# Expert layer: picked rows of 64 tokens gathered, dense passes for 448 tokens

### Which function is being tuned?

```python
def peer(h, w_pq, sub_keys, u_emb, v_emb):
    ...
    best, pos = lax.top_k(cand, PEER_TOPK)
    expert_idx = jnp.take_along_axis(cand_idx, pos, axis=-1)
    gate = jax.nn.softmax(best, axis=-1).astype(h.dtype)
    ...
        a = jax.nn.gelu(jnp.einsum("ced,cd->ce", u_emb[idx], hx), approximate=False)
        return jnp.einsum("ce,ced->cd", g * a, v_emb[idx])
```

### Which lines change?

The first 64 tokens leave both dense passes, the one-hot groups (112 groups of four tokens, not 128) and the stored tables. For these tokens the picked rows are gathered: partition t and partition 64 + t serve token t with 64 picks each, so that 64 steps with one gather of 128 rows (512 KB) make up each pass. GpSimd issues the gathers as indirect DMAs. VectorE multiplies the gathered `u` rows by the token's state and sums along the row (one instruction a step, spread over slots 48 to 125 of `u`), and adds gated `v` rows to a running sum (one a step, spread over slots 4 to 120 of `v`). TensorE transposes the state of the 64 tokens to rows at the start, and at the end adds the two halves into PSUM by a fold matrix. `peer_u` is passed in as a plain table beside the stream. Some semaphores and buffers are shared to make room; their renaming is left out here.

```diff
+LONE, ROWS_U, ROWS_V = 64, 4, 6
+SD, STEPS = S - LONE, S // 8
...
-    A = sb(m, "experts", [P, 2, 2, S])
+    A = sb(m, "experts", [P, 2, 2, SD])
...
+        v_rows = [sb(sc, f"v_row{x_}", [P, D]) for x_ in range(ROWS_V)]
...
+    u_rows = [row_0[:, :], gate_parts[:, 0:2, :].rearrange("p v s -> p (v s)"),
+              norm_sq[:, :, :].rearrange("p v s -> p (v s)"), norm_rs[:, :, :].rearrange("p v s -> p (v s)")]
...
-    GROUPS = S // WT
+    GROUPS = SD // WT
...
+    DOTS_FROM, SUMS_FROM, SUMS_TO = TURN + 12, 4, NKEY - TAIL - 4
+
+    def dots_after(j):
+
+        n = NKEY - 2 - DOTS_FROM
+        return range(*[max(0, min(STEPS, STEPS * (x - DOTS_FROM) // n)) for x in (j, j + 1)])
...
     def peer_pe(e):
...
+            ts = slice(LONE if kind == "u" else 0, S)
             for k in range(KT):
...
-                mm = product3(e, PS[:, i % 2, :], w2, k, (x2[0][:, k, :], x2[1][:, k, :]), k == 0, k == KT - 1)
+                mm = product3(e, PS[:, i % 2, ts], w2, k, (x2[0][:, k, ts], x2[1][:, k, ts]), k == 0, k == KT - 1)
             mm.then_inc(slot_done, 1)
+            if kind == "u" and j == TURN + 2:
+                e.wait_ge(r_h, R_ONCE + 1)
+                for k in range(KT):
+                    mm = e.transpose(PS[:, 2 + k // 4, k % 4 * P:(k % 4 + 1) * P], row_0[:, k * P:(k + 1) * P], ident)
+                mm.then_inc(r_turned, 1)
...
+            if len(js) > 1:
+                e.wait_ge(r_sum, R_MANY + STEPS)
+                for d in range(KT):
+                    e.matmul(PS[:, d, 0:LONE], row_sum[:, d * P:(d + 1) * P], fold[:, :], start=False, stop=False)
...
-                    mm = e.matmul(PS[:, d, :], w2[wv][:, d * P:(d + 1) * P], g_[xv],
+                    mm = e.matmul(PS[:, d, LONE:], w2[wv][:, d * P:(d + 1) * P], g_[xv],
...
     def peer_pool(e):
...
+        def u_row(s):
+            after(e, r_dot, R_MANY + s - ROWS_U + 1 if s >= ROWS_U else 0)
+            e.indirect_dma_start(u_rows[s % ROWS_U], None, a["peer_u"], pick(0, s)).then_inc(ru_in[s % ROWS_U], 16)
+
+        def v_row(s):
+            after(e, r_sum, R_MANY + s - ROWS_V + 1 if s >= ROWS_V else 0)
+            e.indirect_dma_start(v_rows[s % ROWS_V][:, :], None, experts_v, pick(1, s))\
+                .then_inc(rv_in[s % ROWS_V], 16)
+
+        for s in range(STEPS):
+            u_row(s)
+        e.wait_ge(r_dot, R_MANY + STEPS)
+        for b in range(2):
+            e.wait_ge(w_out[b], 64 * ((BLOCKS + 1 - b) // 2))
+        for s in range(ROWS_V):
+            v_row(s)
         e.wait_ge(s_lo, ORDINAL[n_v])
         for n in range(n_v, n_v + NKEY - 2):
             slot_lo(e, n)
+            for s in sums_after(n - n_v - 1):
+                if s + ROWS_V < STEPS:
+                    v_row(s + ROWS_V)
...
     def peer_dve(e):
...
+        key1, key2, gate = (T[0:LONE, x, 0, :] for x in range(3))
+        at = pick_at[0:LONE, :]
+        e.tensor_scalar(at, key2, float(NKEY), float(n_v * NKEY), ALU.mult, ALU.add)
...
+        for x in range(2):
+            ins = e.tensor_tensor(h_twice[:, :, x, :], Hh[:, :, 0:LONE].bitcast(F32), Lo[:, :, 0:LONE].bitcast(F32),
+                                  ALU.add)
+        ins.then_inc(r_h, 1)
...
-            ts = slice(WT * g, WT * g + WT)
+            ts = slice(LONE + WT * g, LONE + WT * g + WT)
...
+            for s in dots_after(n - n_v + NKEY):
+                e.wait_ge(r_rows, R_ONCE + 1)
+                e.wait_ge(ru_in[s % ROWS_U], 16 * (s // ROWS_U + 1))
+                e.scalar_tensor_tensor(out=u_rows[s % ROWS_U], in0=u_rows[s % ROWS_U], scalar=1.0, in1=h_rows[:, :],
+                                       op0=ALU.mult, op1=ALU.mult, accum_out=row_dot[:, s:s + 1]).then_inc(r_dot, 1)
...
+                for s in sums_after(j):
+                    e.drain()
+                    e.wait_ge(rv_in[s % ROWS_V], RV_IN[s % ROWS_V] + 16 * (s // ROWS_V + 1))
+                    if s == 0:
+                        e.tensor_scalar(row_sum[:, :], v_rows[0][:, :], row_gate[:, 0:1], None, ALU.mult)\
+                            .then_inc(r_sum, 1)
+                    else:
+                        e.scalar_tensor_tensor(out=row_sum[:, :], in0=v_rows[s % ROWS_V][:, :],
+                                               scalar=row_gate[:, s:s + 1], in1=row_sum[:, :], op0=ALU.mult,
+                                               op1=ALU.add).then_inc(r_sum, 1)
```

More of the change, by code:

```diff
@@ L134, in build @@
     norm_sq = sb(ctx, "norm_sq", [P, 2, S])
-    norm_r = sb(ctx, "norm_r", [P, S])
-    norm_r2 = sb(ctx, "norm_r2", [P, S])
+    norm_rs = sb(ctx, "norm_r", [P, 2, S])
+    norm_r, norm_r2 = norm_rs[:, 0, :], norm_rs[:, 1, :]
     gain12 = sb(ctx, "gain_product", [P, KT])
@@ L921, in build @@
     m = ExitStack()
+    BLOCKS = SD // WBLK
     keep(m, 2)
@@ L955, in build @@
     with ExitStack() as sc:
[L956 to L959, removed]
+        W_in = sb(sc, "gates_back", [P, 2, BLOCKS, 4, WBLK])
+        A_in = sb(sc, "experts_back", [P, 2, 2, SD])
+        GV = sb(sc, "gated", [P, GBUF, SD])
+        G_hi, G_lo = [sb(sc, "gated_" + x_, [P, GBUF, SD], F32R) for x_ in ("hi", "lo")]
+        v_rows = [sb(sc, f"v_row{x_}", [P, D]) for x_ in range(ROWS_V)]
+    with ExitStack() as sc:
+        sb(sc, "peer_before_rows", [P, 2 * NKEY * WBLK])
+        h_rows = sb(sc, "h_rows", [P, D])
+        row_0 = sb(sc, "u_row0", [P, D])
+        pick_tab, pick_tmp = [sb(sc, "pick_" + x_, [P, 3, STEPS]) for x_ in ("table", "second_half")]
+        pick_at = sb(sc, "pick_index", [P, 2 * STEPS])
+        row_dot, row_act, row_gate = [sb(sc, "row_" + x_, [P, STEPS]) for x_ in ("dot", "gelu", "gate")]
+        fold = sb(sc, "fold", [P, LONE])
     m.close()
+    u_rows = [row_0[:, :], gate_parts[:, 0:2, :].rearrange("p v s -> p (v s)"),
+              norm_sq[:, :, :].rearrange("p v s -> p (v s)"), norm_rs[:, :, :].rearrange("p v s -> p (v s)")]
+    h_twice = row_0[:, :].rearrange("p (k c t) -> p k c t", k=KT, c=2)
+    row_sum = h_rows
     g2 = T[:, 2, :, :].rearrange("p n (h k) -> p (n h) k", k=TOPK)
-    gate_row = norm_r
-    W_dram = nc.dram_tensor("gates_dram", (NKEY // 4, P, S // WBLK, 4, WBLK), F32, kind="Internal").ap()
-    A_dram = nc.dram_tensor("experts_dram", (NKEY // 2, P, 2, S), F32, kind="Internal").ap()
+    W_dram = nc.dram_tensor("gates_dram", (NKEY // 4, P, BLOCKS, 4, WBLK), F32, kind="Internal").ap()
+    A_dram = nc.dram_tensor("experts_dram", (NKEY // 2, P, 2, SD), F32, kind="Internal").ap()
     p_keys, p_ev, p_sc, p_top = sems("peer_", "keys", "evacuated", "scores", "top")
-    t_step, t_tt, t_tabT = sems("gate_", "softmax_step", "turned", "table_T")
+    t_step, t_tabT = sems("gate_", "softmax_step", "table_T")
+    t_tt, T_TURNED = k_rot, 3
     T_SHIFTED, T_EXP, T_TABLE = 1, 2, 3
@@ L973, in build @@
     a_in = [sem(f"experts_in{i}") for i in range(2)]
+    r_tab, r_h, r_turned, r_rows = ln_in, ln_mu, ln_mm, ln_root
+    R_ONCE = 1
+    r_dot, r_sum = ln_sq, ln_sum
+    R_MANY = KT
+    r_half, R_HALF = m1_pos, 16
+    rv_in = [sem(f"expert_row{x_}") for x_ in range(ROWS_V)]
+    ru_in, RV_IN = rv_in[:ROWS_U], [16 * (STEPS // ROWS_U) * (x_ < ROWS_U) for x_ in range(ROWS_V)]
     v_g, v_hi, v_lo, v_out, v_add = sems("v_", "gated", "gated_hi", "gated_lo", "out", "added")
     n_p, n_v = START["peer_heads"], START["peer_v"]
+    experts_v = a["stream"].rearrange("n p c -> (n p) c")
     BEFORE_V = []
@@ L994, in groups_after, with sums_after @@
         return range(GROUPS * (j - first) // n, GROUPS * (j - first + 1) // n)
+    DOTS_FROM, SUMS_FROM, SUMS_TO = TURN + 12, 4, NKEY - TAIL - 4
+    def dots_after(j):
+        n = NKEY - 2 - DOTS_FROM
+        return range(*[max(0, min(STEPS, STEPS * (x - DOTS_FROM) // n)) for x in (j, j + 1)])
+    def sums_after(j):
+        n = SUMS_TO - SUMS_FROM
+        return range(*[max(0, min(STEPS, STEPS * (x - SUMS_FROM) // n)) for x in (j, j + 1)])
     def peer_pe(e):
@@ L1041, in peer_pe @@
             turns = [(d, j) for d in banks for j in js]
+            if js[0] == 0:
+                e.wait_ge(r_rows, R_ONCE + 1)
[3 more added lines that the diff above has]
+                    e.matmul(PS[:, d, 0:LONE], row_sum[:, d * P:(d + 1) * P], fold[:, :], start=False, stop=False)
             if len(js) > 1:
@@ L1071, in first_u @@
             e.wait_ge(n_inv, 3 + j)
-            e.activation(A[:, 0, j, :], u_raw[:, j, :], ACT.Gelu).then_inc(p_ev, 1)
+            e.activation(A[:, 0, j, :], u_raw[:, j, LONE:], ACT.Gelu).then_inc(p_ev, 1)
         e.wait_ge(n_mm, 2 * KT)
@@ L1097, in peer_act @@
                     after(e, a_out[j // 2 % 2], 16 * (j // 4))
-                e.activation(A[:, j // 2 % 2, j % 2, :], PS[:, i % 2, :], ACT.Gelu).then_inc(p_ev, 1)
+                e.activation(A[:, j // 2 % 2, j % 2, :], PS[:, i % 2, LONE:], ACT.Gelu).then_inc(p_ev, 1)
             slot_hi(e, n_p + i + 2)
+            if kind == "u" and j == TURN:
+                e.wait_ge(r_tab, R_ONCE + 1)
```

(74 more changed lines are left out.)

### Where does the old version spend its time?

The page is one execution under the profiler, slowest core; times in us unless marked ns, Lnnn a source line. Parts: engine busy times, 40 slices in busy tenths (PEclk is TensorE's granted clock), DMA queues, the critical chain, the costliest instruction groups (busy, mean ns, idle before and its releaser), DMA issues.

```text
span 3474.6 us, 43049 instructions
## 1 busy us (share of the span) xinstructions
PE 3425.9 (99%) x16522; PEld 2791.9 (80%) x16530; DVE 1991.5 (57%) x3136; ACT 1258.6 (36%) x1848; POOL 903.0 (26%) x379
## 2 busy tenths in 40 slices
PE   7999999999999999999999999999999999999998
PEld 5877788888888888888888887888768888888886
DVE  7899769788888886322222226320568765632205
ACT  3334533223333333322222224332345656333215
POOL 0010243441000000444444443444121000444432
PEclk9999999999999999999999999999999999999999
DMA  3211233333565456555555552222322222322222
GB/s 124 94 52 44 102 103 122 122 122 128 176 206 171 167 174 217 205 194 194 194 194 194 194 194 91 97 97 97 117 66 76 72 79 73 122 97 97 97 97 85
DMA packets 144167, 447.27 MB, mean 129 GB/s; under 512 B 12840, under 2 KB 45992, under 8 KB 139744
## 3 DMA queue, kind: packets, MB, share of 16 engines
q1 hardware_dynamic: 107968, 405.26, 34.1%
q10 hardware_dynamic: 36000, 39.27, 3.2%
HBM read 373.16 MB, written 71.32 MB: 128 GB/s over the span
## 4 chain that ended last, share of the span: by engine, by line
PE 86%; DVE 8%; DVEq 3%; ACT 1%; issue 1%; DMA 1%; POOL 0%; SPq 0%; ACTq 0%; POOLq 0%
PE ps L207 53%; PE ps L1053 20%; PE ps L1360 6%; PE ps L1036 3%; DVE conv_out L755 2%; PE ps L2367 1%; DVEq L742 1%; PE ps L1637 1%; DVE m_gates L2116 1%; PE ps L1581 1%; PE ps L1723 1%; PE ps L1706 0%; DVE norm_r L279 0%; DVEq L817 0%; DVE x_low L259 0%
## 5 line engine op out<-in xcount | busy, mean ns | idle before, releaser
L207 PE MATMUL ps<-h_norm_hi,slot_parts 128*128 128x512 f32 x4576 | 1457.8, 395 | 10.9 <-DVE x_low L237 6.7
L195 POOL TENSOR_TENSOR slot_parts<-ring,slot_parts 128x1024 fp32r<-128x1024 f32 x362 | 880.8, 2434 | 2254.0 <-ACT slot_parts L191 2254.0
L207 PEld LDWEIGHTS ps<-h_norm_hi,slot_parts 128*128 128x128 f32 x4576 | 859.4, 188 | 204.9 <-issue 9.1
L207 PE MATMUL ps<-x_low,slot_parts 128*128 128x512 f32 x2224 | 864.9, 389 | 0.0
L191 ACT ACTIVATE slot_parts<-ring 128x1024 fp32r<-128x1024 f32 x560 | 589.3, 1053 | 473.7 <-DMA ring<-in_stream 305.1
L1053 PE MATMUL ps<-gated_hi,slot_parts 128*128 128x512 f32 x2048 | 630.9, 389 | 0.3 <-DVE slot_parts L195 0.3
L207 PEld LDWEIGHTS ps<-x_low,slot_parts 128*128 128x128 f32 x2224 | 418.7, 188 | 86.9
L1053 PEld LDWEIGHTS ps<-gated_hi,slot_parts 128*128 128x128 f32 x2048 | 384.4, 188 | 80.6 <-DVE slot_parts L195 0.8
L195 DVE TENSOR_TENSOR slot_parts<-ring,slot_parts 128x1024 fp32r<-128x1024 f32 x198 | 242.8, 1226 | 357.2 <-ACT slot_parts L191 352.0
L1053 PE MATMUL ps<-gated_lo,slot_parts 128*128 128x512 f32 x1024 | 398.4, 389 | 0.0
L1286 DVE TENSOR_TENSOR gated<-gates_back,experts_back 128x512 f32<-128x512 f32 x128 | 93.4, 730 | 498.8 <-DMA experts_back<-experts_dram 479.3
(11 more groups left out here) (407 smaller groups left out, 3495.6 us busy)
## 6 DMA issues: line engine op xcount, KB each, us to landing
ring<-in_stream SPq DMA_DIRECT2D x560, 512.0 KB, 3.3
experts_dram<-experts SPq DMA_DIRECT2D x64, 512.0 KB, 4.7
gates_dram<-gates_by_key ACTq DMA_DIRECT2D x32, 1024.0 KB, 10.8
gates_back<-gates_dram SPq DMA_DIRECT2D x32, 1024.0 KB, 4.8
experts_back<-experts_dram SPq DMA_DIRECT2D x64, 512.0 KB, 5.2
x_res<-in_xT SPq DMA_DIRECT2D x4, 512.0 KB, 8.1
x_res<-in_xT SPq DMA_DIRECT2D x1, 2048.0 KB, 8.4
x_dram<-x_res SPq DMA_DIRECT2D x4, 512.0 KB, 3.3
```

The source lines that it names most:

```text
L195: e.tensor_tensor(to[:, BUFFER[n], 1, :], ring[:, n % RING, :], to[:, BUFFER[n], 0, :].bitcast(F32), ALU.subtract).then_inc(s_lo, 1)
L207: mm = e.matmul(psum, w2[wv][:, k, :], x2[xv], start=start and v == 0, stop=stop and v == 2)
```

### What were the times without the change?

| what | before |
|---|---|
| time, median of 3 runs | 3474.71 us (3473.66 to 3476.45) |
| span of the profiled execution | 3474.6 us |
| TensorE matmul (PE) busy | 3425.9 us, 99% |
| TensorE weight load (PEld) busy | 2791.9 us, 80% |
| VectorE (DVE) busy | 1991.5 us, 57% |
| ScalarE (ACT) busy | 1258.6 us, 36% |
| GpSimd (POOL) busy | 903.0 us, 26% |
| DMA | 447.27 MB, mean 129 GB/s |

### What was expected?

TensorE was taken to bound the kernel where the change acts, with VectorE becoming the bound in `u` from slot 49 to 120. Gains of 86 (`v`) + 6 (`u`) - 2 (extra work) = 90 us gave 3385 us, range 3350 to 3425.

### Faster or slower?

Faster: a run takes 3.0% less time than it did.

The changed kernel takes 3371.02 us (median of 4 runs, 3364.40 to 3374.31) against 3474.85 us for the kernel before on the same chip (4 runs, 3473.66 to 3476.45). The ratio is 0.9698, with a 95% interval of 0.9685 to 0.9712: 104 us or 3.0% less.

The account below looks back on a forecast made before the run.

Parts of the forecast that it names:

- 86 us in the `v` pass: Second pass: 128 slots x 24 matmuls, each 28 ns shorter at 448 columns, save 86 us.
- 6 in the `u` pass: First pass: some 20 us from 32 slots among the heads, less turn and last slots, leave about 5 to 10 us.
- 2 us of extra work: The fold and the extra transposes cost 2 us.
- What it feared: Both passes: GpSimd over 5.6 us a gather or VectorE's dot near 1.9 us; about 3500 us. Chance of slower 0.09.
- proportional to columns: Dense passes: a matmul's time goes by columns, 226 ns at 512 and 198 ns at 448, 28 ns less.
- the bound of the `u` pass after slot 48: Slots 49 to 120: VectorE needs 6.65 us a slot against TensorE's 5.7 after, 6.6 before; that gain is lost.
- The one-hot group: First pass: a group costs VectorE 1.76 + 2 x 0.69 + 0.1 = 3.24 us.
- The turn: First pass: VectorE's table comes late and grows by 3 us, costing about 10 us.
- The heads: First pass: some 20 us of gain remain from the 32 slots among the heads.

Follow-up runs that it names:

- after: The changed kernel, with the first 64 tokens gathered instead of in the dense passes, against the kernel before: 3371.02 us, ratio 0.9698.

### Why was the prediction right in its sum and wrong in its parts?

The kernel went from 3474.9 to 3371.0 us. The forecast was 3385 us, from a gain of 86 us in the `v` pass and 6 in the `u` pass, less 2 us of extra work. The traces show 71 and 38; the extra work on TensorE, the fold and the transposes, is busy for 1.9 and 1.0 us.

**The main cause of the gain: TensorE sets the pace of the `v` pass, and each of its 3072 matmuls takes 448 columns, not 512.** The pass fell from 697.0 to 625.8 us. With the matmuls alone put back to 512 columns, and all the gathering kept, it took 698.2 us and the kernel 3437.2 us. The forecast had this right, and also that VectorE and GpSimd have room for sums and gathers there. What it feared, over 5.6 us of GpSimd for a gather or 1.9 us of VectorE for a dot, did not come: they took 1.2 to 1.7 and 1.23 us.

**The size of that term was wrong.** It took the time as proportional to columns, 226 to 198 ns from one matmul to the next. In the `v` pass the mean distance went from 226.9 to 203.7 ns, 23 ns and not 28. With 384 columns the commonest distance is 173 ns, 53 ns below that of 512, or 26.7 ns for 64 columns; a part of some 13 ns does not shrink. By that line 448 columns would take 200 ns; most tenths of the `v` pass show 202.7, in one execution 206.7. The mis-sized term is the proportion, 15 us too much in this pass. In the `u` pass it came nearer: among the heads matmuls of `u` that follow each other without a wait (under 240 ns) stood 228.9 ns apart before and 202.5 after, 26 ns less.

**VectorE does become the bound of the `u` pass after slot 48.** This was forecast, and two changes show it while a third rules out the gathers' traffic. With dots over 16 columns alone, slots 48 to 120 fell from 459.7 to 427.0 us and the kernel to 3335.4 us. With 64 columns fewer in TensorE's matmuls they stayed at 461.9 us. With gathers that bring 1/64 of the bytes they stayed at 459.8 us and the kernel at 3375.6 us, so it is the dots' time on VectorE that holds the stretch, not the traffic or the arrival of the rows.

**But the loss was sized too high, and with it the `u` pass came out 32 us short.** The forecast took all of the gain after slot 48 as lost, because VectorE would need 6.65 us a slot against 6.6 before; measured were 6.38 against 6.55, 12 us over 72 slots. From its start to the next instruction's a dot cost 1.22 us and not 1.35, a subtraction 1.14 and not 1.23. The one-hot group was right, 3.22 us against 3.24. Slots 37 to 48, which have no dots yet, gave another 12 us; the sum left them out. The turn took back 6 us, not 10 (TensorE waited 6.5 us for VectorE's table). The heads gave 18 of the forecast 20 us (28 of their 32 slots are in the count), for the reason forecast: with 384 columns they got another 17 us shorter, so TensorE sets their pace.

**Where the rest of the columns' worth went.** At the 26.4 ns seen among the heads the `u` pass had 128 x 24 x 26.4 ns = 81 us to gain, and 16 groups fewer at 0.68 us another 11. It got 38 of these 92 us. With the dots alone shortened the `u` pass took 35 us less (793.2 against 828.0 us). So most of what is missing was paid for 64 dots on the one engine that had no time left. The rest, of which the turn is a part, was not taken apart.

The two errors, 15 us too much in `v` and some 32 too little in `u`, have opposite signs and partly cancel: that the total missed by only 14 us is luck.

### What carries over to other kernels?

When a pass is bound by TensorE, taking tokens out of it is worth what the trace shows per matmul and not the share of columns; two widths in the trace give the fixed part to within some ns (448 columns took 3 to 7 ns more than that line in the `v` pass). Then add up the other engine's work per slot before work is moved onto it: here 77 us of dots (59 of the 64) stood in a stretch where VectorE had 13% left, and the same kind of work cost nothing in the pass where it had 76% left. A chain of waits that runs through an engine shows that this engine always had something to do, not that the stretch gets shorter with it: among the heads it ran through VectorE, and it was TensorE's columns that counted.

### What did the runs show of the hardware?

**A busy VectorE can be waiting for GpSimd.** Two instructions of after, from the timeline among the heads (start, us, engine, line):

```profile
572.16 2.39 POOL L197 TENSOR_TENSOR slot_parts<-ring,slot_parts 128x1024 fp32r<-128x1024 f32 x1 [2.45 <-ACT slot_parts L193]
572.19 2.44 DVE L1299 CAST top_index_f<-top_index 128x128 bf16<-128x128 uint32 x1
```

The cast takes 227 ns where no GpSimd instruction is in the way; here it began 0.03 us after GpSimd's subtraction and ended 0.08 us after it. The same was seen in the `v` pass: the product of gates and gelu took 621 ns alone and 2334 ns on average beside a GpSimd subtraction (5657 at most), and the running sum 1285 and 1814 ns. Beside the issue of a gather alone they stayed at 621 and 1285 ns. That is how VectorE can be busy for 97% of the heads and not set their pace: over slots 3 to 31 the seven casts took 12.7 us in after and 1.6 us with 384 columns, and VectorE's busy time fell with the length of the heads, from 218.6 to 201.3 us. The Trainium skill, SBUF — State Buffer, section "Who interferes with whom", says that VectorE and GpSimd share one pair of ports as "an exclusive lock"; the lengths here agree with that.

**448 columns did not settle at one distance.** At 512 columns the matmuls of the `v` pass stood 226 or 227 ns apart throughout, at 384 columns mostly 173 or 174. At 448 they repeated 199, 202, 203, 206 and 207 ns. Most tenths of the pass averaged 202.7 ns in the profiled execution of after and 206.7 in that with short dots:

```profile
1650.00:1750.00 100.00, 100.00 (x486) 90.88 (x485) 56.43 (x53) 31.83 (x41) 62.93 (x32) 1.00 0.72 256
```

486 matmuls in 100 us, at the full granted clock, where after did 495. Over the pass 4 ns are 12 us, and the runs of after spread over 10 us, against 3 us before. The profiled executions of after and of the small gathers, with 202.7 ns, were the fastest of their four, that of the short dots, with 206.7, the slowest of its four. That the spread comes from these two rhythms is not shown beyond this, and what picks one was not tried. The Trainium skill, TensorE: Matmul & The Clock Gate, section "Back-to-back issue gap", gives N / 2.4 + 2.5 ns for N columns at the high clock, for an isolated matmul: its 26.7 ns for 64 columns agree with 512 against 384 columns here, its constant does not (some 13 ns here).

**A wait at the turn was followed by a lower clock.** Two stretches of after:

```profile
780.00:790.00 10.00, 3.53 (x19) 2.95 (x18) 8.78 (x12) 4.07 (x5) 2.50 (x1) 0.91 0.27 95
790.00:800.00 10.00, 9.48 (x40) 8.51 (x40) 9.49 (x23) 1.93 (x3) 0.00 (x0) 0.75 0.18 55
```

TensorE was busy for 3.5 of 10 us while it waited for VectorE's table, and then the granted clock averaged 0.75, halfway between 1.2 and 2.4 GHz, over the 10 us in which work came back. In the 384-column kernel, where TensorE waited more often, the granted clock averaged 0.96 over slots 48 to 120, against 0.99 in after; the stretch got only 2 us longer, since VectorE set its pace.
